# A decoder trunk step on one core: half-width doubling steps of the inverse, and one count moved from ScalarE to VectorE

## The chip, the cores and the metric

The kernel runs on one core of a Trainium2 chip. The metric is the device time of one execution in microseconds, from runs of the same kernel; a profile of one such execution stands beside them. The core has TensorE (matrix products into PSUM), VectorE, ScalarE, POOL and SyncE, each with its own in-order stream of instructions; they meet at semaphores.

## What is computed

One inference step of a hybrid decoder layer for a prompt of 2048 tokens and eight sample tokens. The layer has three parallel mixers (sparse attention with an indexer, gated DeltaNet with four heads, Mamba-2 SSD with eight heads), a cross attention and a gated feed-forward. Two pieces of it matter here. The first is the chunked delta rule, whose chunks need the inverse of a unit lower triangular matrix:

```python
a_mat = jnp.where(strict, jnp.einsum('bhnid,bhnjd->bhnij', kb, k) * decay, 0.0)
t_inv = lax.linalg.triangular_solve(a_mat + eye, eye, left_side=True, lower=True)
u = t_inv @ (v * beta[..., None])
w = t_inv @ (kb * jnp.exp(gc)[..., None])
```

The second is the choice of keys: each query keeps its 256 highest index scores, `vals, idx = lax.top_k(score, 256)` over the visible keys.

## The kernel before

The program runs its stages one behind the other: normalisation and projections, the index scores (`stage_index`), the scan (`stage_scan`), the sparse attention, output projection and cross attention, and the feed-forward. The diff touches the scan and the helper class `Selection`.

`stage_scan` goes over the 16 tiles of 128 tokens. In pass t each engine works on tile t (`here`), prepares tile t+1 (`nxt`) and finishes tile t-1 (`prev`), in an order written out by hand, one list per engine. In that order three strands are interleaved: the delta rule, the SSD scan, and the search for the selection thresholds, which has nothing to do with the tile and only uses free time.

**The inverse.** Per head, T holds the inverse of the 128 x 128 triangle so far (blocks of 2^l on the diagonal), TT its transpose, AT the transposed strict triangle. Level l = 1 to 6 doubles the block. `level_x` forms the product of AT and T into PSUM bank `la`, `masked` on VectorE multiplies it with the mask of the level, which keeps the blocks under the diagonal, and writes X; `level_y` multiplies TT and X into `la`, `update_T` subtracts that from T; `level_yt` multiplies X and TT into `lb`, `update_TT` subtracts that from TT. The last level needs no T. Each product is done for four heads, and each float32 product is two instructions on TensorE, so a group of the trace has eight. VectorE's instructions cover the four heads at once, 128 partitions x 512 elements. X is one buffer, so `masked` of a level waits for the `level_yt` of the level before.

**The selection.** The threshold of each query block is found bit by bit, 32 bits, two a pass (`one`, `two`). A bit needs the number of scores at or above a proposed value for each of 15 blocks of scores. Blocks 0 to HERE-1 are counted on VectorE (`count_here`, compare and add up, 128 x 384, 512, 640), the rest on ScalarE (`count`, Sign with an accumulator, 128 x 768 up to 2048). `take` waits for the counts of a part (blocks 0 to 8, or 9 to 14) and keeps or drops the bit, `propose` writes the next values to try.

Lines named below: L1331 (`level_x`), L1345 (`level_y`), L1351 (`level_yt`) on TensorE; L1004 (`masked`), L1008 (`update_T`), L1012 (`update_TT`), L1131 (the SSD product with its mask, 256 elements), L1121 (an instruction that runs once a pass), L1822 (`count_here`) on VectorE; L1833 (`count`) on ScalarE. L1403 are row sums of the SSD part, 16 products of 128 columns; L1447 its outputs, 16 products of 64 columns; L1313 and L1314 products of keys on 64 rows; L1378 and L1379 the delta rule's outputs, 64 columns; L1281 is `squares`; L997 the memset of the SSD state at the start of the scan; L798 POOL's squares of the first tile.

Of the kernel before, what the change touches and what calls it, by code (L numbers as in the profile page):

```python
# [21 lines left out]
ALU = mybir.AluOpType  # L22
# [5 lines left out]
P = 128  # L28
# [505 lines left out]
def heads(ap, n):  # L534

    return ap.unsqueeze(1).broadcast_to([ap.shape[0], n, ap.shape[1]])
# [4 lines left out]
M_LEV = 5  # L541
# [125 lines left out]
def stage_scan(nc, A, gates, masks, sel):  # L667
# [3 lines left out]
    with Scope(nc, "sn") as s:  # L671
        m = lambda c: masks[:, c]
# [8 lines left out]
        E = s.sb("E", [P, 2, 36])  # L681
        er = s.sb("er", [P, 2, 2, P])
        eb = s.sb("eb", [P, 4])
        dec, decT, Am, T, X = (s.sb(n, [P, 4, P]) for n in ("dec", "decT", "Am", "T", "X"))
        AT = s.sb("AT", [P, 2, 4, P])
        TT = s.sb("TT", [P, 2, 4, P])
        attT = s.sb("attT", [P, 2, 4, P])
# [19 lines left out]
        b_a, b_b, b_c, b_d, b_m, b_1, b_2, b_3 = (s.ps(n, [P, 4 * P]) for n in  # L707
                                                  ("la", "lb", "c", "d", "m", "s1", "s2", "s3"))
        four = lambda bank: bank[:].rearrange("p (h n) -> p h n", n=P)
        eight = lambda bank: bank[:].rearrange("p (h d) -> p h d", d=SP)  # L710
        M_ER, M_G, M_S = 0, 256, 384
        LEV = range(1, 7)
        ph = Steps(s.sem("pe_head"), "sum gates flip kk flipA")
        pl = Steps(s.sem("pe_level"), "x1 y1 yt1 x2 y2 yt2 x3 y3 yt3 x4 y4 yt4 x5 y5 x6 yt5 yt6")
        pt = Steps(s.sem("pe_tail"), "ks vn s o flipo")
# [3 lines left out]
        vl = Steps(s.sem("v_level"), "X1 T1 TT1 X2 T2 TT2 X3 T3 TT3 X4 T4 TT4 X5 T5 X6 TT5 TT6")  # L719
# [22 lines left out]
        with nc.Block() as block:  # L742
# [251 lines left out]
            def _(dve):  # L994
                dve.memset(eps[:], EPS)
                sel.clear(dve)
                dve.memset(H[:], 0.0)  # L997
                dve.memset(S[:], 0.0).then_inc(c_v0, 1)
                dve.wait_ge(c_v0, 1)

                def masked(t, l):
                    pl.wait(dve, t, f"x{l}")
                    pl.wait(dve, *((t, f"yt{l - 1}") if l > 1 else (t - 1, "yt6")))
                    vl.done(dve.tensor_tensor(X[:], four(b_a), heads(m(M_LEV + l), 4), ALU.mult), f"X{l}")  # L1004

                def update_T(t, l):
                    pl.wait(dve, t, f"y{l}")
                    vl.done(dve.tensor_tensor(T[:], T[:], four(b_a), ALU.subtract), f"T{l}")  # L1008

                def update_TT(t, l):  # L1010
                    pl.wait(dve, t, f"yt{l}")
                    vl.done(dve.tensor_tensor(TT[:, t % 2], TT[:, t % 2], four(b_b), ALU.subtract), f"TT{l}")  # L1012

                def norm(t):
                    dve.wait_ge(c_in[t % 2], nth(t))
# [90 lines left out]
                def copy_oT(t):  # L1106
                    pt.wait(dve, t, "flipo")
                    wait(dve, c_oT, 16 * t)
                    vo.done(dve.tensor_copy(oT[:], b_m[:, 0:2 * P].rearrange("p (a n) -> p a n", n=P)), "oT")
# [9 lines left out]
                def ssd_clip(t):  # L1119
                    vq.wait(dve, t, "df1")  # L1120
                    vq.done(dve.tensor_scalar(df[:], df[:], 0.0, None, ALU.min), "neg")  # L1121
# [29 lines left out]
                def ssd_state(t):  # L1151
                    pq.wait(dve, t, "h")
                    gn.wait(dve, t, "Hd")
                    vq.done(dve.tensor_tensor(H[:], H[:], eight(b_2), ALU.add), "H")
# [23 lines left out]
                for t in passes:  # L1178
                    here, nxt, prev = ok(t), ok(t + 1), ok(t - 1)
                    one, two = 2 * t + 1, 2 * t + 2  # L1180
                    if here:
                        masked(t, 1)
                    if prev:
                        right_side(t - 1)
                    if here:
                        ssd_decay(t)
                        update_T(t, 1)
                        sel.count_here(dve, 0)
                    if ok(t - 2):
                        copy_oT(t - 2)  # L1190
                    if here:
                        update_TT(t, 1)
                        ssd_clip(t)
                    if t == 1:
                        dve.wait_ge(c_c, 48)
                    if prev:
                        ssd_out(t - 1)
                    if here:
                        masked(t, 2)
                    if prev:  # L1200
                        new_values(t - 1)
                    if here:
                        sel.take(dve, one - 1, 1)
                        sel.propose(dve, one, 1)
                        update_T(t, 2)
                        sel.count_here(dve, 1)
                    if prev:
                        ssd_yT(t - 1)
                    if nxt:
                        norm(t + 1)  # L1210
                    if here:
                        update_TT(t, 2)
                        ssd_x(t)
                        masked(t, 3)
                        ssd_weigh(t)
                        sel.count_here(dve, 2)
                    if prev:
                        state(t - 1)
                        raw_out(t - 1)
                    if here:  # L1220
                        update_T(t, 3)
                        update_TT(t, 3)
                        sel.take(dve, one, 0)
                    if here and nxt:
                        sel.propose(dve, two, 0)
                    if here:
                        masked(t, 4)
                        ssd_weigh_2(t)
                        ssd_cb(t)
                        ssd_y(t)  # L1230
                    if prev:
                        sum_out(t - 1)
                    if nxt:
                        sel.count_here(dve, 1)
                    if here:
                        update_T(t, 4)
                        sel.take(dve, one, 1)
                    if here and nxt:
                        sel.propose(dve, two, 1)
                    if nxt:  # L1240
                        decays(t + 1)
                        copy_kv(t + 1)
                        clip(t + 1)
                    if here:
                        update_TT(t, 4)
                    if nxt:
                        sel.count_here(dve, 2)
                    if here:
                        masked(t, 5)
                        ssd_state(t)  # L1250
                    if prev:
                        scale_out(t - 1)
                        gate_out(t - 1)
                    if here:
                        update_T(t, 5)
                    if nxt:
                        products_T(t + 1)
                    if nxt:
                        sel.count_here(dve, 0)
                        if t < 0:  # L1260
                            dve.wait_ge(c_goal, 16)
                        sel.take(dve, two, 0)
                        sel.propose(dve, two + 1, 0)
                        products(t + 1)
                    if here:
                        ssd_gate(t)
                        masked(t, 6)
                        update_TT(t, 5)
                    if nxt:
                        copy_AT(t + 1)  # L1270
                    if here:
                        ssd_gate_2(t)
                        update_TT(t, 6)

            @block.tensor
            def _(pe):
# [47 lines left out]
                def level_x(t, l):  # L1324
                    vh.wait(pe, t, "AT")
                    if l == 1:
                        gi.wait(pe, t, "T")
                    else:
                        vl.wait(pe, t, f"T{l - 1}")
                    for h in range(4):  # L1330
                        last = pe.matmul(four(b_a)[:, h], AT[:, t % 2, h], T[:, h], start=True, stop=True)  # L1331
                    pl.done(last, f"x{l}")

                def products_wait(t, l):
# [7 lines left out]
                def level_y(t, l):  # L1342
                    products_wait(t, l)
                    for h in range(4):
                        last = pe.matmul(four(b_a)[:, h], TT[:, t % 2, h], X[:, h], start=True, stop=True)  # L1345
                    pl.done(last, f"y{l}")

                def level_yt(t, l):
                    products_wait(t, l)
                    for h in range(4):  # L1350
                        last = pe.matmul(four(b_b)[:, h], X[:, h], TT[:, t % 2, h], start=True, stop=True)  # L1351
                    pl.done(last, f"yt{l}")

                def from_state(t):
# [103 lines left out]
                for t in passes:  # L1458
                    here, nxt, prev = ok(t), ok(t + 1), ok(t - 1)
# [302 lines left out]
    return score[:, OFF[SEL[n]]:OFF[SEL[n]] + P * (SEL[n] + 1)]  # L1762


HERE, SPLIT = 3, 9
PART = (slice(0, SPLIT), slice(SPLIT, NSEL))


# [2210 lines left out]
```

## Time and profile before

| | |
|---|---|
| runs | 3941.16, 3966.12, 3968.52 us; median 3966.12 |
| profiled execution | 3939.68 us, span of its instructions 3937.9 us |
| busy in the span | TensorE 92%, VectorE 66%, ScalarE 48%, POOL 12% |
| granted clock of TensorE, mean | 0.945 |
| the scan | about 960 to 1665 us of the span |

Times in the trace are microseconds from the start of the span, unless marked ns. A row of a timeline shows start, duration, engine, line, operation, output<-inputs, shape and count, and in brackets how long the engine stood idle before it and what released it. A row of grouped instructions shows the count, then busy us and mean ns of one, then the idle time before them. The granted clock is the share of TensorE's full clock that the chip lets through: 1.00 is 2.4 GHz, 0.50 is 1.2 GHz.

### The profile page before, as it was taken

The page shows a single profiled execution, that of the slowest core. Times are in us where ns is not written, and L with a number is a line of the kernel's source. Part 1 is how long each engine was busy: PE and PEld are TensorE (multiplying, and loading weights), DVE is VectorE, ACT ScalarE, POOL GpSimd, SP SyncE. Part 2 cuts the span into 40 slices and gives each one's busy share as a digit, 9 for nine tenths or more (in the row PEclk, how much of TensorE's full clock was granted, in tenths as well). Part 3 has the DMA queues.
Part 4 walks back from the last instruction along what each step waited for, and adds up shares of the span by engine and source line. Part 5 has one row for each costly group of instructions (what it writes and reads, how often), then busy time and mean ns, then how long its engine had stood idle before and what let it go on. Part 6 is the DMA issues. An engine that isn't in the chain of part 4 may idle for free. (4 is left out here: it accounts for less than half of the span.)

```text
span 3937.9 us, 56148 instructions
## 1 busy us (share of the span) xinstructions
PE 3612.2 (92%) x20463; PEld 3078.6 (78%) x20463; DVE 2614.4 (66%) x4135; ACT 1875.7 (48%) x3089; POOL 474.2 (12%) x392
## 2 busy tenths in 40 slices
PE   8999999787898888869989999899999999989999
PEld 7889999643787777759855555599999999978877
DVE  3234451297789888879727754388788788846566
ACT  5532112386999999746522233243343344422233
POOL 0012221000444444300002300000000000000000
PEclk9999999866899999979989999899999999999999
DMA  3254666521011111051034332157767555548565
GB/s 121 85 190 122 199 188 212 158 44 38 22 52 36 37 52 36 24 150 41 22 135 141 121 106 93 39 186 213 217 197 218 180 187 179 161 156 321 198 256 189
DMA packets 297104, 524.13 MB, mean 133 GB/s; under 512 B 55764, under 2 KB 180108, under 8 KB 287500
## 3 DMA queue, kind: packets, MB, share of 16 engines
q1 hardware_dynamic: 284156, 440.14, 34.0%
q0 software_dynamic: 8064, 69.21, 7.4%
q10 hardware_dynamic: 4640, 11.61, 0.7%
q8 instruction: 144, 2.36, 0.2%
q14 instruction: 100, 0.82, 0.1%
HBM read 408.39 MB, written 182.37 MB: 150 GB/s over the span
## 5 line engine op out<-in xcount | busy, mean ns | idle before, releaser
L156 PE MATMUL all_p_bank<-fu_v_hi,fu_w_hi 128*128 128x344 f32 (+1 forms) x1848 | 593.4, 321 | 25.6 <-DVE fu_w_lo L3235 17.5
L156 PE MATMUL all_p_bank<-fu_v_hi,fu_w_lo 128*128 128x344 f32 (+1 forms) x1848 | 593.1, 321 | 0.0
L156 PE MATMUL all_p_bank<-fu_v_lo,fu_w_hi 128*128 128x344 f32 (+1 forms) x1848 | 592.1, 320 | 0.0
L1833 ACT ACTIVATE sn_junk<-sc_score,sl_nfb 128x768 bf16<-128x768 f32 (+11 forms) x384 | 551.1, 1438 | 1.2 <-DVE sl_nfb L1813 0.9
L156 PEld LDWEIGHTS all_p_bank<-fu_v_hi,fu_w_hi 128*128 128x128 f32 x1848 | 349.1, 189 | 31.5 <-DVE fu_w_lo L3235 22.1
L156 PEld LDWEIGHTS all_p_bank<-fu_v_lo,fu_w_hi 128*128 128x128 f32 x1848 | 349.4, 189 | 0.0
L156 PEld LDWEIGHTS all_p_bank<-fu_v_hi,fu_w_lo 128*128 128x128 f32 x1848 | 349.2, 189 | 0.0
L156 PE MATMUL fp_p_o<-fp_hn_hi,h_w_hi 128*128 128x412 f32 (+1 forms) x840 | 295.9, 352 | 13.9 <-DVE h_hn_lo L464 8.8
L156 PE MATMUL fp_p_o<-fp_hn_hi,h_w_lo 128*128 128x412 f32 (+1 forms) x840 | 294.6, 351 | 0.0
L156 PE MATMUL fp_p_o<-h_hn_lo,h_w_hi 128*128 128x412 f32 (+1 forms) x840 | 294.3, 350 | 0.0
L2714 PE MATMUL mc_p_mix<-wt_w_out,mc_mix 128*128 128x512 f32 x544 | 257.7, 615 | 22.8 <-DMA wt_w_out<-in_w_out 10.0
L3235 DVE TENSOR_TENSOR fu_w_lo<-fu_w,fu_w_hi 128x1024 fp32r<-128x1024 f32 (+1 forms) x197 | 273.8, 1390 | 0.0
L3436 PE MATMUL all_p_bank<-all_hn_lo 128*128 128x512 f32 x836 | 227.9, 392 | 10.8 <-DVE fd_ring_lo L3709 10.8
L434 ACT ACTIVATE fp_raw<-fp_p_o 128x412 f32<-128x412 f32 (+1 forms) x105 | 53.9, 513 | 365.4 <-PE fp_p_o L156 284.9
L3158 ACT ACTIVATE fu_w_hi<-fu_w 128x1024 fp32r<-128x1024 f32 x66 | 70.0, 1061 | 325.9 <-DMA fu_w<-scratch_w_sum 308.2
L2714 PEld LDWEIGHTS mc_p_mix<-wt_w_out,mc_mix 128*128 128x128 f32 x544 | 100.3, 195 | 135.6 <-issue 130.2
L3436 PEld LDWEIGHTS all_p_bank<-all_hn_lo 128*128 128x128 f32 x836 | 158.1, 189 | 44.6 <-DVE fd_ring_lo L3709 11.2
L3239 DVE TENSOR_TENSOR fu_raw<-all_p_bank,fu_raw 128x344 f32<-128x344 f32 (+1 forms) x264 | 128.2, 507 | 79.7 <-PE all_p_bank L156 54.1
L156 PEld LDWEIGHTS fp_p_o<-fp_hn_hi,h_w_hi 128*128 128x128 f32 x840 | 159.1, 189 | 14.5 <-issue 8.9
L1703 ACT ACTIVATE ix_rel<-ix_p_d 128x512 f32<-128x512 f32 (+3 forms) x304 | 147.7, 548 | 27.8 <-PE ix_p_d L1662 18.1
L156 PEld LDWEIGHTS fp_p_o<-fp_hn_hi,h_w_lo 128*128 128x128 f32 x840 | 159.7, 190 | 1.2
L1736 DVE SCALAR_TENSOR_TENSOR sc_score<-ix_rel,ix_ws,sc_score 128x512 f32<-128x512 f32 (+3 forms) x266 | 160.4, 676 | 0.1
(538 smaller groups left out, 8013.3 us busy)
## 6 DMA issues: line engine op xcount, KB each, us to landing
fu_w<-scratch_w_sum SPq DMA_DIRECT2D x264, 256.0 KB, 4.0
fu_w<-in_w_quarter SPq DMA_DIRECT2D x198, 256.0 KB, 3.9
scratch_w_sum<-in_w_quarter POOLq DMA_DIRECT2D x6, 5632.0 KB, 36.6
fd_ring<-scratch_act SPq DMA_DIRECT2D x48, 704.0 KB, 5.5
scratch_down_sum<-in_down_quarter POOLq DMA_DIRECT2D x24, 704.0 KB
all_hn<-scratch_act SPq DMA_DIRECT2D x24, 704.0 KB, 5.9
scratch_conv<-fp_acc SPq DMA_DIRECT2D x14, 1028.0 KB, 6.6
scratch_halves<-fp_acc_lo SPq DMA_DIRECT2D x14, 1024.0 KB, 7.5
```

Source lines behind the costliest of these rows:

```text
L156: last = pe.matmul(out, a, b, start=k == 0, stop=k == n - 1)
L434: act.activation(raw[:, i.u, 3 + at:3 + at + n], ps[:, c, 0:n], ACT.Copy).then_inc(c_raw, 1)
L1703: act.activation(rel[:, at % RING, 0:w], ps[at % RING][:, 0:w], ACT.Relu).then_inc(c_rel, 1)
L1736: ins = dve.scalar_tensor_tensor(dst, rel[:, at % RING, 0:w], ws[:, b, h:h + 1], dst, ALU.mult, ALU.add)
L1833: act.activation(self.junk[0:p, j % 2, 0:w], src, ACT.Sign, bias=self.nfb[0:p, n:n + 1].bitcast(F32), accum_out=self.cnt[0:p, n:n + 1]).th ...
L2714: last = pe.matmul(p_mix[:, c], mix[:, t % 2, k], wo[:, k, bass.ts(c, CHUNK)], start=k == 0, stop=k == KT - 1)
L3158: act.activation(high_of(2), factors(i, 2), ACT.Copy).then_inc(c_hi[2], 1)
L3235: dve.tensor_tensor(low_of(g), factors(i, g), high_of(g).bitcast(F32), ALU.subtract).then_inc(c_lo[g], 1)
L3239: dve.tensor_tensor(dst, a, b, op).then_inc(c_ed, 1)
L3436: last = pe.matmul(out, a[:, f], b[:, f], start=start, stop=stop)
```

## The change

The doubling steps work on the columns that change. Of T these are, in each block of two halves, the columns of the first half; of TT those of the second half. `side` picks them out of an operand in SBUF (pieces of 2^l columns), `packed` puts them side by side in PSUM. The three products of a level then stream 64 columns a head and not 128, with the same weights of 128 columns; the three VectorE instructions cover 256 elements and not 512. X becomes six buffers, one for each level, cleared once at the start; `masked` no longer waits for the `level_yt` of the level before but for that of its own level in the tile before.

HERE goes from 3 to 4: the counts over the block of 768 columns, two a pass, move from ScalarE to VectorE. One stands behind `update_TT` of level 3, the other behind `ssd_state`.

```diff
-        dec, decT, Am, T, X = (s.sb(n, [P, 4, P]) for n in ("dec", "decT", "Am", "T", "X"))
+        dec, decT, Am, T = (s.sb(n, [P, 4, P]) for n in ("dec", "decT", "Am", "T"))
+        X = s.sb("X", [P, 6, 4, P])
...
+        def side(ap, l, u):
+
+            if len(ap.shape) == 2:
+                return ap.rearrange("p (g u j) -> p g u j", u=2, j=1 << l)[:, :, u]
+            return ap.rearrange("p h (g u j) -> p h g u j", u=2, j=1 << l)[:, :, :, u]
+
+        def packed(bank, l):
+
+            return bank[:, 0:2 * P].rearrange("p (h g j) -> p h g j", h=4, j=1 << l)
+
+        def level_mask(l):
+            own = side(m(M_LEV + l), l, 0)
+            return own.unsqueeze(1).broadcast_to([P, 4, own.shape[1], own.shape[2]])
...
+                dve.memset(X[:], 0.0)
...
                 def masked(t, l):
                     pl.wait(dve, t, f"x{l}")
-                    pl.wait(dve, *((t, f"yt{l - 1}") if l > 1 else (t - 1, "yt6")))
-                    vl.done(dve.tensor_tensor(X[:], four(b_a), heads(m(M_LEV + l), 4), ALU.mult), f"X{l}")
+                    pl.wait(dve, t - 1, f"yt{l}")
+                    vl.done(dve.tensor_tensor(side(X[:, l - 1], l, 0), packed(b_a, l), level_mask(l), ALU.mult), f"X{l}")
...
-                    vl.done(dve.tensor_tensor(T[:], T[:], four(b_a), ALU.subtract), f"T{l}")
+                    old = side(T[:], l, 0)
+                    vl.done(dve.tensor_tensor(old, old, packed(b_a, l), ALU.subtract), f"T{l}")
...
-                    vl.done(dve.tensor_tensor(TT[:, t % 2], TT[:, t % 2], four(b_b), ALU.subtract), f"TT{l}")
+                    old = side(TT[:, t % 2], l, 1)
+                    vl.done(dve.tensor_tensor(old, old, packed(b_b, l), ALU.subtract), f"TT{l}")
...
                         update_T(t, 3)
                         update_TT(t, 3)
+                        sel.count_here(dve, 3)
                         sel.take(dve, one, 0)
...
                         masked(t, 5)
                         ssd_state(t)
+                    if nxt:
+                        sel.count_here(dve, 3)
...
-                        last = pe.matmul(four(b_a)[:, h], AT[:, t % 2, h], T[:, h], start=True, stop=True)
+                        last = pe.matmul(packed(b_a, l)[:, h], AT[:, t % 2, h], side(T[:, h], l, 0), start=True, stop=True)
...
-                        last = pe.matmul(four(b_a)[:, h], TT[:, t % 2, h], X[:, h], start=True, stop=True)
+                        last = pe.matmul(packed(b_a, l)[:, h], TT[:, t % 2, h], side(X[:, l - 1, h], l, 0), start=True, stop=True)
...
-                        last = pe.matmul(four(b_b)[:, h], X[:, h], TT[:, t % 2, h], start=True, stop=True)
+                        last = pe.matmul(packed(b_b, l)[:, h], X[:, l - 1, h], side(TT[:, t % 2, h], l, 1), start=True, stop=True)
...
-HERE, SPLIT = 3, 9
+HERE, SPLIT = 4, 9
```

## Rows read from the trace of the kernel before

**Rows 1.** The page's first line.
```profile
span 3937.9 us, 56148 instructions
```
**Rows 2.** VectorE's L1121, once a pass: the group, then starts on the timeline.
```profile
L1121 DVE TENSOR_SCALAR sn_df<-sn_df x16: 682/684/686, 1003.1 to 1632.4; 128x1024 f32<-128x1024 f32 x16
...
1253.29 0.69 DVE L1121 TENSOR_SCALAR sn_df<-sn_df 128x1024 f32<-128x1024 f32 x1
...
1294.53 0.69 DVE L1121 TENSOR_SCALAR sn_df<-sn_df 128x1024 f32<-128x1024 f32 x1
...
1336.79 0.68 DVE L1121 TENSOR_SCALAR sn_df<-sn_df 128x1024 f32<-128x1024 f32 x1
...
1379.66 0.69 DVE L1121 TENSOR_SCALAR sn_df<-sn_df 128x1024 f32<-128x1024 f32 x1
```
**Rows 3.** Windows: length; PE, PEld, DVE, ACT, POOL busy; granted clock; DMA share, GB/s.
```profile
1212.08:1253.30 41.22, 34.99 (x281) 31.27 (x280) 37.98 (x85) 40.23 (x64) 18.10 (x17) 1.00 0.15 42
1206.83:1219.02 12.19, 11.27 (x98) 10.35 (x97) 10.95 (x26) 11.64 (x19) 1.97 (x3) 1.00 0.45 130
1219.02:1225.43 6.41, 6.41 (x45) 5.83 (x45) 5.67 (x15) 6.41 (x8) 3.67 (x5) 1.00 0.01 3
...
1234.24:1248.05 13.81, 9.68 (x87) 8.82 (x88) 12.85 (x28) 13.51 (x23) 7.72 (x7) 1.00 0.04 11
```
**Rows 4.** Waits from 1000 to 1640 us: total us, times, longest us.
```profile
ACT sn_rn L901 <- PE sn_p_d L1281: 12.5, 14, 2.3
...
ACT sn_ysq L949 <- DVE sn_y L1164: 7.0, 13, 1.9
...
DVE sn_X L1004 <- PE sn_p_lb L1351: 4.6, 4, 1.9
```
**Rows 5.** Windows of the granted clock in two passes (columns as in rows 3).
```profile
1300.00:1319.50 19.50, 16.92 (x131) 14.54 (x130) 18.47 (x39) 19.47 (x31) 10.18 (x11) 1.00 0.09 28
1320.00:1326.30 6.30, 6.30 (x32) 6.30 (x32) 6.06 (x16) 6.30 (x10) 1.95 (x2) 0.50 0.07 21
...
1347.20:1350.20 3.00, 3.00 (x15) 2.91 (x15) 1.48 (x5) 3.00 (x5) 0.20 (x1) 0.50 0.00 0
```
**Rows 6.** TensorE's timeline ahead of these two falls.
```profile
1316.70 0.37 PE L1313 MATMUL sn_p_c<-sn_qk 64*128 64x128 f32 x1 [1.17 <-DVE sn_kv L1025]
...
1319.37 1.79 PE L1345 MATMUL sn_p_la<-sn_X,sn_TT 128*128 128x128 f32 x8 [1.40 <-DVE sn_X L1004]
...
1343.74 0.43 PE L1378 MATMUL sn_p_c<-sn_S,sn_qg 64*128 64x64 f32 x2
...
1346.28 0.43 PE L1379 MATMUL sn_p_d<-sn_vn,sn_attT 128*128 128x64 f32 x2
```
**Rows 7.** TensorE's timeline: sixteen products, at clock 1.00 twice, then at 0.50.
```profile
1206.83 1.95 PE L1403 MATMUL sn_p_s<-cs_masks,mx_gates 128*128 128x128 f32 x16
...
1237.90 1.90 PE L1447 MATMUL sn_p_s<-sn_xdt,sn_df 128*128 128x64 f32 x16
...
1320.95 3.51 PE L1447 MATMUL sn_p_s<-sn_xdt,sn_df 128*128 128x64 f32 x16
```
**Rows 8.** Groups by shape, 1000 to 1640 us: VectorE, then ScalarE.
```profile
L1004 DVE TENSOR_TENSOR sn_X<-sn_p_la,cs_masks 128x512 f32<-128x512 f32 x92 | 63.0, 685 | 27.8 <-PE sn_p_la L1331 23.0 <-PE sn_p_lb L1351 4.6
...
L1822 DVE TENSOR_SCALAR_CACHE_REDUCE sn_low<-sc_score,sl_fb 128x640 bf16<-128x640 f32 x30 | 26.1, 869 | 0.0
L1822 DVE TENSOR_SCALAR_CACHE_REDUCE sn_low<-sc_score,sl_fb 128x512 bf16<-128x512 f32 x31 | 22.9, 737 | 0.0
...
L1131 DVE TENSOR_TENSOR sn_cb<-sn_p_s,cs_masks 128x256 f32<-128x256 f32 x15 | 6.2, 417 | 0.0
...
L1833 ACT ACTIVATE sn_junk<-sc_score,sl_nfb 128x768 bf16<-128x768 f32 x30 | 27.6, 920 | 0.1
```
**Rows 9.** The start of the scan on VectorE's and POOL's timelines.
```profile
967.79 0.48 DVE L997 MEMSET sn_H<- 128x512 f32 x1
...
971.39 1.04 POOL L798 TENSOR_TENSOR sn_sq<-sn_qkv 128x512 f32<-128x512 f32 x1 [267.26 <-DMA sn_qkv<-scratch_conv]
```

## The prediction

> **What bounds the kernel now.** I read the page first, for the span that the sum is made against: 3937.9 us [rows 1]; the execution's own time is 3939.68 us, so 1.8 us lie around the span. That is 26 us below the median of the three runs shown (3966.12) and 1.5 us below the fastest of them (3941.16); a measurement of this kernel can tell about 1% (some 40 us) from no change. The diff touches the scan alone. The starts of one instruction that runs once in a pass give its pace: sixteen starts from 1003.1 to 1632.4 us, fifteen steps, a mean of 41.95 us; the step from 1253.29 to 1294.53 is an undisturbed one, 41.24 us [rows 2]. So what the change is worth is sixteen times what it does to a pass, and 1 us in a pass is 16 us of the span.
>
> Then the busy times of one undisturbed pass of 41.22 us [rows 3]: ScalarE 40.23, VectorE 37.98, TensorE 34.99, POOL 18.10. Three engines are nearly full. The list of waits says how they hang together: ScalarE waits for TensorE's `squares` 12.5 us and for VectorE's y 7.0 us in the whole scan [rows 4], about 1.2 us a pass; the reader is to see that ScalarE has almost no slack, and that the ring of TensorE and VectorE (products, mask, products, subtraction, six times) is what it waits for.
>
> Last I read the granted clock. In the scan it is not steady: 1.00 (2.4 GHz) in a stretch of 19.5 us, 0.50 (1.2 GHz) in the next 6.3, and 0.50 again for 3 us in the next pass [rows 5]. From 1040 to 1620 us I count ten such falls. Before five of them TensorE had done the sixteen key products of L1313 and L1314 on 64 rows and had waited before and behind them (1.17 and 1.40 us); before four it had done the sixteen output products of L1378 and L1379, 64 columns each [rows 6]; before one it stood at the seam of two passes. No fall comes in the middle of the level products, which are 128 columns wide and stand on either side of these places. And while the clock is down, the sixteen 64-column products of L1447 run back to back from 1320.95 to 1324.46 us without bringing it up [rows 5, 7]; it rises behind 128-column level products.
>
> **The change part by part, at today's clock.** Level instructions on VectorE: 6 masks, 5 T, 6 TT, 17 a pass, each from 512 to 256 elements a partition. The mask takes 685 ns at 512; a PSUM product with a mask at 256 takes 417 [rows 8]. 17 x 0.268 = 4.6 us less on VectorE. The strided side of the operand has no row; its bounds are this halving and no gain at all, and I take the halving, because the 256-element row is the same operation with PSUM and a mask.
>
> Level products on TensorE: 17 groups of eight instructions, 136 in a pass, from 128 to 64 moving columns, still with 128 columns of weights each. Sixteen products of 64 columns take 1.90 us (L1447), sixteen of 128 columns 1.95 (L1403), both at the full clock [rows 7]. So the halving gives 0.05 us a group at most: the loads of the weights set the pace. I take nothing.
>
> The count over 768 columns: two a pass leave ScalarE, at 920 ns each with the next one starting as the accumulator is read: 2 x 0.92 = 1.8 us less. Two come to VectorE: 737 ns at 512 columns, 869 at 640, so 869 + 132 = 1.00 us at 768, the reading of the sum partly under the next instruction: 2 us more [rows 8]. Net on VectorE 4.6 - 2.0 = 2.6 us less. No queue is passed by a DMA: nothing that SP or POOL issues moves. `take` of part 0 now waits for four counts of VectorE's own and five of ScalarE (three and six before); behind it on VectorE stand `propose` and the next mask, and for `propose` ScalarE's next counts. The wait that grows is for VectorE's own instructions just in front, in order, and costs no more than these.
>
> Six buffers for X instead of one: the mask no longer waits for the TT product of the level before. That wait is 4.6 us in four cases of the whole scan [rows 4], so at most 5 us come of it; I cost it at nothing. The clearing of X is a new memset of 3072 elements before anything else in the scan starts: the one of 512 takes 0.48 us, so about 2.9. The others wait for its semaphore, but POOL's first instruction, on which the first products hang, stands until the DMA of `qkv` has landed at 971.39 us, 3 us behind the end of that memset [rows 9]: hidden by that load; uncovered it would be 3 us, once.
>
> Sum at today's clock: ScalarE gives 1.8 us a pass and VectorE more, so a pass falls by 1.8, and by 2.6 if VectorE's lead also removes ScalarE's waits: 29 to 42 us in sixteen passes, 3898 to 3911 us.
>
> **What the halving does to the clock.** This is where I leave that sum. After the change all 136 level products are what L1447 is now: 64 columns streamed behind a full load of weights. Today they are the wide work between the two places where the clock falls; then they are more of what stands in those places. A product's price at the low clock is in the rows: L1447, 3.51 us against 1.90, 0.85 us more for each us of TensorE's work [rows 7]. What share of a pass goes to the low clock has no row. The lower bound is today's (ten short stretches in fourteen passes), the upper the whole pass. I choose by place. From the output products to the sums (1219.02 to 1225.43 us) and from the key products over the seam to the row sums L1403 (1234.24 to 1248.05) the pass is made of 64-row, 64-column and level products; between them stand L1403, `squares`, the sums, the flips and the 256-column products, which stay wide. TensorE is busy 6.41 and 9.68 us in these two stretches [rows 3], 16.1 together. Of the third, from L1403 to the output products (11.27 us busy), the later part is level and 64-column products again; I take a quarter of it, 2.8 us. (16.1 + 2.8) x 0.85 = 16.1 us more. The waits in the first two, 13.81 - 9.68 = 4.1 us, go, since the others then run ahead of TensorE. So a pass takes 41.2 + 16.1 - 4.1 = 53.2 us, 11.25 over the mean of 41.95; TensorE bounds it, and what ScalarE and VectorE gain is worth nothing there. 16 x 11.25 = 180 us: 3939.7 + 180 = 4120 us.
>
> Its own bounds: the longer of the two stretches alone, 9.68 x 0.85 - 4.1 = +4.1, a pass of 45.3 and 3994 us; the whole of the third stretch too (11.27 us busy in 12.19 [rows 3], 0.9 of waits), (16.1 + 11.3) x 0.85 - 5.0 = +18.3, a pass of 59.5 and 4220 us. All of TensorE's work at the low clock, 35.0 x 0.85 - 6.2 = +23.5, would be 4300 us.
>
> **The rivals.** *The clock stays as it is, and the other side wins.* It needs the low stretches to follow from waits and not from narrow products: TensorE's waits of 1.1 to 1.4 us stand beside the key products [rows 6], and these get shorter as VectorE does. For it: five of ten falls have such waits. Against it: at the output products TensorE doesn't wait at all and the clock falls, and L1447 without a wait does not lift it. Time: 3911, at best 3898 us. It decides from the point where the granted clock, over whole passes, stays above 0.9. The Trainium skill has this rule: its page "TensorE: Matmul & The Clock Gate", section "HAM oscillation — how this bites in real kernels", lays the fall to idle gaps between bursts of matmuls. By that rule nothing would fall more often here and 3911 us would stand; this trace, with falls behind products run without a gap, bears it out only in part.
>
> *The clock falls more often, but at today's price.* The pass with a fall at the key products takes 42.26 us, the one with a fall at the output products 42.87, against 41.24 [rows 2, 5]: 1.0 and 1.6 us, since part of the delay is hidden. With both in each pass: 41.2 - 1.8 + 1.0 + 1.6 = 42.0 us, as now: 3941 us. For it: these are measured prices. Against it: they are so low because dense products follow and lift the clock; these are the ones that get narrow.
>
> *The halving doesn't come on VectorE*, if pieces of two elements at level 1 or four at level 2 are read no faster than whole rows. Then VectorE has 38 + 2 = 40 us of work in a pass [rows 3, 8] and is the next bound: a pass between 41 and 43, 3940 to 3970 us. The low clock would come on top.
>
> **How the numbers follow.** Low clock in half of TensorE's work: 0.65. Falls at today's price: 0.15. Clock unchanged: 0.16. No halving on VectorE: 0.04. The predicted time is that of the likeliest, 4120 us, its own range 3994 to 4220. The range for 8 times in 10 takes in the two cases near 3911 and 3941 and leaves out the far ends: 3905 to 4220 us. Faster by over 1% is only the far end of the unchanged clock, with fewer falls than today: 0.09. Within 1%: the rest of it (0.07), most of today's price (0.12) and half of the last (0.02): 0.21. Slower by over 1%: 0.70.
>
> **What would show it.** In the changed kernel's profile: mask, T and TT at about 0.41 us; counts of 768 on VectorE at 1.0 us; L1345, L1351 and L1331 with 64 columns at today's pace when the clock is 1.00; passes of about 53 us; the granted clock of the scan well under 0.9, low behind the output and key products and through the level products; VectorE and ScalarE waiting for TensorE. If the clock stays at 1.00 in most of the scan and its passes take 39 to 40 us, the step about the clock was wrong, and the sum at today's clock holds. If the clock falls and the passes stay near 42, the price was.

## The result, and the profile of the changed kernel

| | before | changed |
|---|---|---|
| median of 16 runs each | 3959.44 us (3940.80 to 3973.80) | 3982.19 us (3966.96 to 4021.20) |
| ratio of the medians | | 1.0062, interval 1.0041 to 1.0083 |
| profiled execution, its span | 3939.68, 3937.9 us [rows 1] | 3970.04, 3968.3 us |
| a pass of the scan, mean | 41.95 us [rows 2] | 44.04 us |
| granted clock of the execution | 0.945 | 0.924 |

So the change costs 0.6%, 23 us by the medians, within the 1% that was called no change; 4120 us was forecast, 180 us more than the profiled execution of the kernel before. The direction is the one forecast, its size an eighth. The profiled execution of the kernel before is one of its quick ones, 20 us under the median of its runs, so passes held against its 41.95 us overstate a loss and understate a gain. In the changed kernel the lines shift: the pass marker L1121 is now L1140, `masked`, `update_T`, `update_TT` are L1021, L1026, L1031, `level_x`, `level_y`, `level_yt` are L1353, L1367, L1373, the row sums L1425, the 64-column SSD outputs L1469, `squares` L1303, the key products L1335 and L1336, the delta rule's outputs L1400 and L1401, the 256-column products L1454.

The marker instruction of the changed kernel, the view of one line (minimum, median, maximum in ns, first and last start), against [rows 2]:

```profile
L1140 DVE TENSOR_SCALAR sn_df<-sn_df x16: 684/686/687, 1005.1 to 1665.7; 128x1024 f32<-128x1024 f32 x16
```

(1665.7 - 1005.1) / 15 = 44.04 us a pass, 2.09 more than before; the fifteen steps make 31.3 us, and the spans differ by 3968.3 - 3937.9 = 30.4: the first marker comes 2.0 us later than before, and what lies behind the last one is 2.9 us shorter. The windows of the changed kernel, columns as in [rows 3]: a whole pass, three stretches in it, the scan.

```profile
1266.83:1311.27 44.44, 42.11 (x280) 38.61 (x280) 35.03 (x88) 38.42 (x60) 18.10 (x17) 0.81 0.14 40
1277.70:1281.10 3.40, 3.40 (x15) 3.04 (x14) 2.07 (x8) 3.40 (x6) 0.00 (x0) 0.51 0.00 0
1281.10:1294.80 13.70, 12.00 (x96) 10.41 (x95) 13.03 (x27) 13.06 (x23) 8.12 (x7) 1.00 0.01 1
1294.80:1308.45 13.65, 13.35 (x66) 13.14 (x66) 7.93 (x25) 9.94 (x17) 5.51 (x4) 0.50 0.04 11
1000.00:1680.00 680.00, 631.42 (x4273) 576.16 (x4273) 536.18 (x1332) 592.73 (x906) 272.91 (x259) 0.84 0.13 36
```

Against [rows 3] the roles have turned round: TensorE is busy 42.11 of 44.44 us, VectorE and ScalarE have 9 and 6 us to spare. The granted clock is 0.84 over the scan. Each pass has two low stretches, one of 3.4 us behind the output products and one of 10.2 or 13.7 us over the seam of two passes. Their lengths, read off the record of the clock between the first and the last marker, add up to 221.5 us of 660.6, 33.5%; before it was 57.8 of 629.3, 9.2%. This is the "low share" below. Of the fifteen stretches at the seam ten are 10.2 us long and five 13.7. The seam on TensorE's timeline (columns as in [rows 2], in brackets the idle time before and its releaser):

```profile
1291.23 1.10 PE L1367 MATMUL sn_p_la<-sn_X,sn_TT 128*128 128x64 f32 x8 [0.87 <-DVE sn_X L1021]
1292.17 1.95 PE L1469 MATMUL sn_p_s<-sn_xdt,sn_df 128*128 128x64 f32 x16
1295.10 1.94 PE L1353 MATMUL sn_p_la<-sn_T,sn_AT 128*128 128x64 f32 x8 [0.98 <-DVE sn_T L1026]
1296.84 1.92 PE L1373 MATMUL sn_p_lb<-sn_TT,sn_X 128*128 128x64 f32 x8
...
1304.38 3.72 PE L1425 MATMUL sn_p_s<-cs_masks,mx_gates 128*128 128x128 f32 x16
1307.89 1.28 PE L1367 MATMUL sn_p_la<-sn_X,sn_TT 128*128 128x64 f32 x8
1309.01 1.07 PE L1303 MATMUL sn_p_d<-sn_sq,cs_masks 128*128 128x512 f32 x2
1309.92 1.00 PE L1373 MATMUL sn_p_lb<-sn_TT,sn_X 128*128 128x64 f32 x8
```

A level group of eight takes 1.92 to 1.94 us here and 1.00 at the full clock; the row sums, 128 columns wide, take 3.72 against 1.95 [rows 7], and only behind them is the clock back. Who pays shows in the list of waits of the changed kernel over the scan (total us, times, longest us), against [rows 4]:

```profile
...
ACT sn_rn L917 <- PE sn_p_d L1303: 72.8, 15, 5.3
...
DVE sn_X L1021 <- PE sn_p_la L1353: 49.5, 29, 2.5
...
DVE sn_df L1135 <- PE sn_p_s L1425: 37.3, 16, 2.4
```

ScalarE waits for `squares`, the first thing behind the low stretch, 4.9 us a pass (72.8 / 15); before it was 0.9.

### The profile page after: what moved, and what is told of

Its sections match the earlier page's. It is cut to its first block and busy times, and to the rows that moved or that the text cites. A ratio compares the mean times of both kernels' runs of the same rounds, so it can differ in the third digit from the quotient of the medians.

```text
span 3968.3 us, 56144 instructions
## 1 busy us (share of the span) xinstructions
PE 3679.7 (93%) x20463; PEld 3149.7 (79%) x20463; DVE 2576.1 (65%) x4200; ACT 1847.1 (47%) x3025; POOL 471.6 (12%) x392
## 5 line engine op out<-in xcount | busy, mean ns | idle before, releaser
L1855 ACT ACTIVATE sn_junk<-sc_score,sl_nfb 128x896 bf16<-128x896 f32 (+10 forms) x352 | 521.6, 1484 | 8.4 <-DVE sl_nfb L1835 4.3
L3458 PEld LDWEIGHTS all_p_bank<-all_hn_lo 128*128 128x128 f32 x836 | 158.1, 189 | 45.0 <-DVE fd_ring_lo L3731 11.4
```

The lines of the kernel that those rows point to most:

```text
L1855: act.activation(self.junk[0:p, j % 2, 0:w], src, ACT.Sign, bias=self.nfb[0:p, n:n + 1].bitcast(F32), accum_out=self.cnt[0:p, n:n + 1]).th ...
L3458: last = pe.matmul(out, a[:, f], b[:, f], start=start, stop=stop)
```

## The experiments

All times stand against runs of the kernel before made on the same chip beside them; the ratio is that of the medians, with its 95% interval. Pass and low share are those of the profiled execution; the profiled executions also differ in what lies behind the last marker, by up to 22 us among these kernels, which the pass does not hold.

| kernel | columns of level products | VectorE | 768 counted on | us | ratio | pass us | low share |
|---|---|---|---|---|---|---|---|
| before | 128 | full | ScalarE | 3959.44 to 3967.36 | 1 | 41.95 | 9% |
| count alone | 128 | full | VectorE | 3951.71 | 0.9984 (0.9963 to 1.0004) | 43.01 | 17% |
| halving alone | 64 | half | ScalarE | 3956.79 | 1.0004 (0.9982 to 1.0026) | 42.01 | 22% |
| the change | 64 | half | VectorE | 3982.19 | 1.0062 (1.0041 to 1.0083) | 44.04 | 34% |
| VectorE's halving alone | 128 | half | ScalarE | 3908.59 | 0.9868 (0.9840 to 0.9896) | 39.88 | 9% |
| change, TensorE wide | 128 | half | VectorE | 3904.04 | 0.9864 (0.9835 to 0.9892) | 39.74 | 6% |

**The two parts, each alone.** In the first the counts go back, in the second the inverse is that of the kernel before and only the counts move.

```diff
-                        sel.count_here(dve, 3)
...
-                    if nxt:
-                        sel.count_here(dve, 3)
...
-HERE, SPLIT = 4, 9
+HERE, SPLIT = 3, 9
```

> Half-width level steps as in the change, but the count over 768 columns stays on ScalarE (three blocks counted on VectorE). Theory of the clock (half-width level products let TensorE's clock fall in a longer stretch of each pass, and TensorE then sets the pace): the granted clock of the scan stays near 0.83, low in some 13 us around the seam and 3 us at the output products of a pass; passes near 44 us; time as the changed kernel's, 15 to 30 us over before. Rival (the two counts of 768 columns in VectorE's order delay its ring with TensorE): without them VectorE only gains 4.6 us a pass, passes of 39 to 41 us, 15 to 40 us under before.

> Level steps at full width as before, only the count over 768 columns moved to VectorE. Theory of the clock: granted clock of the scan near 0.95 as before; VectorE, nearly full before, gets 2 us more in a pass and ScalarE loses 1.8, so a pass of 42 to 44 us: 0 to 30 us over before, by VectorE and not by the clock. Rival (the counts are what made the changed kernel slower): the whole of its loss comes back here, 20 us or more over before, with a clock near 0.95.

Neither part alone changes the time by more than its interval, both together lose. Both expectations missed: the halving alone was to be 15 to 30 us over the kernel before, or 15 to 40 under it, and is 5 us under (3956.79 against 3961.75 beside it); the count alone was to be 0 to 30 us over with the clock as before, and is 10 us under with a low share nearly twice as large. Both parts raise the low share, by different ways. With the counts moved and the products 128 wide, most falls are those at the key products, as before, but there are more of them, and the wait in front of them has grown: 1.84 us in most passes, where in the kernel before it is 1.17 to 1.20 in all thirteen passes from 1100 us on, with a fall or without (TensorE's timeline of the count-alone kernel, then a pass of the kernel before that has no fall there):

```profile
1236.07 0.37 PE L1316 MATMUL sn_p_c<-sn_qk 64*128 64x128 f32 x1 [1.84 <-DVE sn_kv L1025]
...
1238.74 2.08 PE L1348 MATMUL sn_p_la<-sn_X,sn_TT 128*128 128x128 f32 x8 [1.41 <-DVE sn_X L1004]
1240.61 3.52 PE L1450 MATMUL sn_p_s<-sn_xdt,sn_df 128*128 128x64 f32 x16
```
```profile
1234.24 0.37 PE L1313 MATMUL sn_p_c<-sn_qk 64*128 64x128 f32 x1 [1.18 <-DVE sn_kv L1025]
```

From 1060 us on, in the count-alone kernel, all twelve passes with a wait of 1.52 to 1.86 us there have a fall at it and the two with 1.38 and 1.41 us have none; before, with 1.17 to 1.20 us, it is five of the thirteen.

With the halving alone the falls are the two of the changed kernel, but not in each pass: apart from the first and the last, three lengths take turns, 42.46 us (with the seam's stretch alone), 44.04 (with both) and 39.79 (with the 3.4 us one alone).

**TensorE wide, VectorE half.** The products stream all 128 columns into the whole bank, as before; VectorE reads only the half that changes, out of the full bank. The lines are written here as they come out; in the kernel a list WIDE names the levels that are wide, here all six.

```diff
-    vl.done(dve.tensor_tensor(side(X[:, l - 1], l, 0), packed(b_a, l), level_mask(l), ALU.mult), f"X{l}")
+    vl.done(dve.tensor_tensor(side(X[:, l - 1], l, 0), side(four(b_a), l, 0), level_mask(l), ALU.mult), f"X{l}")
...
-    last = pe.matmul(packed(b_a, l)[:, h], AT[:, t % 2, h], side(T[:, h], l, 0), start=True, stop=True)
+    last = pe.matmul(four(b_a)[:, h], AT[:, t % 2, h], T[:, h], start=True, stop=True)
```

(`update_T`, `update_TT`, `level_y` and `level_yt` in the same way.)

> The changed kernel, but TensorE's level products stream all 128 columns as before; VectorE still works on half of them, reading its columns out of the full bank. Theory of the clock: the granted clock of the scan is 0.95 or more, passes of 39 to 40 us, 30 to 45 us under before (about 3915 us). Rival (the moved counts, or the strided half-width operands of VectorE, delay the ring): the pass stays at 43 to 44 us with a high clock, 15 to 30 us over before.

3904.04 us: faster than both kernels, 1.4% under the one before (ratio 0.9864, 0.9835 to 0.9892). The pass is as expected, the time is not: 58 us under the kernel before where 30 to 45 were said. The level products have twice the columns of the change to stream, and the kernel is 3982.19 - 3904.04 = 78 us quicker. Windows of this kernel, the scan and one pass without a fall, and the seam on its timeline:

```profile
1000.00:1600.00 600.00, 540.21 (x4158) 484.61 (x4158) 525.30 (x1299) 576.97 (x887) 269.66 (x254) 0.97 0.14 40
...
1201.40:1240.96 39.56, 35.06 (x281) 31.32 (x280) 35.57 (x89) 38.33 (x60) 18.10 (x17) 1.00 0.15 44
```
```profile
1224.64 1.16 PE L1379 MATMUL sn_p_la<-sn_X,sn_TT 128*128 128x128 f32 x8 [0.87 <-DVE sn_X L1027]
1225.64 1.90 PE L1481 MATMUL sn_p_s<-sn_xdt,sn_df 128*128 128x64 f32 x16
...
1228.86 1.13 PE L1365 MATMUL sn_p_la<-sn_T,sn_AT 128*128 128x128 f32 x8 [1.33 <-DVE sn_T L1032]
1229.83 1.06 PE L1385 MATMUL sn_p_lb<-sn_TT,sn_X 128*128 128x128 f32 x8
```

Laid beside the seam of the changed kernel: the same order, the same 64-column outputs between, a first wait of 0.87 us in both and a second one of 1.33 here against 0.98 there. Here the waits are no shorter, and the clock stays at 1.00; there it is 0.50.

**Width, or reading in pieces?** The wide kernel differs from the change in one more thing: its moving operands are read in one piece, not in pieces of 2^l columns. So the change once more, 64 columns wide, read in one piece.

```diff
-    last = pe.matmul(packed(b_a, l)[:, h], AT[:, t % 2, h], side(T[:, h], l, 0), start=True, stop=True)
+    last = pe.matmul(b_a[:, h * 64:h * 64 + 64], AT[:, t % 2, h], T[:, h, 0:P // 2], start=True, stop=True)
```

> The changed kernel (3982 us, pass 44.04 us, 33% of its passes low) with the moving operands of the level products read as the first 64 columns of each head in one piece, and not as the pieces of 2^l columns; weights, widths, groups, waits and VectorE's instructions stay. The columns are not the ones that the inverse needs: the inverse and all that follows from it is left wrong, and the time is that of the same instructions. If the width of the products brings the clock down, nothing changes: pass 43.5 to 44.5 us, low share 28 to 36%, 3970 to 3995 us. If the reading in pieces does (it is the other thing in which the variant with wide products differs), the passes come near that variant's 39.74 us: low share under 12%, 3900 to 3925 us.

3984.77 us, ratio 1.0066 (1.0031 to 1.0101), pass 44.30, low share 35%: the change over again. It is the width. (This kernel leaves the true inverse out: the instructions are those of the change, the numbers in them are not.)

**Where the narrow products stand.** Levels 1, 5 and 6 (around the seam) wide and 2 to 4 narrow, and the complement. WIDE holds the levels that are done as in the kernel with TensorE wide; the others are those of the change.

```diff
+        WIDE = (1, 5, 6)
```
```diff
+        WIDE = (2, 3, 4)
```

> The changed kernel, with full-width products at levels 1, 5 and 6 alone, those that stand around the seam of two passes. Theory of the clock: the long low stretch at the seam (10 to 14 us a pass) goes, at most the 3 us at the output products stay; clock of the scan 0.92 to 0.97, passes of 39.5 to 41 us, 15 to 40 us under before. If instead the clock follows the amount of narrow work in a pass wherever it stands, about half of the low time stays: clock near 0.89, passes near 42.5 us.

> As the changed kernel, but TensorE's products of levels 2 to 4 stream all 128 columns; levels 1, 5 and 6 stay at 64. It is the complement of the run with levels 1, 5 and 6 wide (pass 40.71 us, 3922 us). If what counts is where the narrow products stand, the long low stretches of 10 to 14 us at the seam of two passes stay, those behind the output products mostly go, a pass takes 42.0 to 43.5 us and the time is 3945 to 3970 us. If only the number of narrow products counts, it is half as in the other run: pass about 40.7, 3922 us, and low stretches of about 15% of the scan.

Levels 1, 5, 6 wide: 3922.14 us, ratio 0.9920 (0.9885 to 0.9954), pass 40.71, low share 15%, and no stretch begins at the seam. Levels 2 to 4 wide: 3964.11 us, ratio 1.0007 (0.9989 to 1.0025), pass 43.47, low share 34%. Both have about half of the products narrow (9 and 8 of the 17 groups), so the place decides, not the number. Windows of the second kernel, two seams and what lies between, then one low stretch of the first, which begins behind its output products at 1224.40, and what follows:

```profile
1247.90:1261.60 13.70, 12.89 (x64) 12.49 (x64) 8.55 (x25) 10.87 (x19) 5.97 (x5) 0.50 0.04 11
1261.60:1288.80 27.20, 25.52 (x201) 22.52 (x200) 24.51 (x60) 25.08 (x39) 9.72 (x11) 1.00 0.20 59
1288.80:1305.80 17.00, 17.00 (x85) 16.76 (x84) 10.81 (x29) 13.24 (x21) 8.36 (x7) 0.50 0.03 10
```
```profile
1224.40:1241.50 17.10, 17.10 (x69) 14.72 (x68) 9.48 (x27) 12.55 (x21) 5.20 (x5) 0.50 0.00 0
1241.50:1309.60 68.10, 61.52 (x502) 55.56 (x500) 61.21 (x153) 65.40 (x100) 31.65 (x30) 1.00 0.18 51
```

The stretches of 17.0 and 17.1 us have no idle time of TensorE in them at all. The first kernel has a 17.1 us stretch in four of its first six passes, and afterwards only stretches of 3.4 us, in passes of 38.86 (none) and 40.3 us (one): the order of work alone does not say which pass falls. The 17.1 us stretches were not expected. Like the 3.4 us stretch of the change, they hold the four 256-column products behind the outputs; but there the gate sums that follow run at the low clock, and in the change at the full one. The kernel with levels 1, 5 and 6 wide, then the change:

```profile
1227.10 2.02 PE L1466 MATMUL sn_p_s<-sn_H,sn_cv 128*128 128x256 f32 x4
...
1232.04 0.80 PE L1332 MATMUL sn_p_d<-cs_masks,mx_gates 128*128 128x128 f32 x2
```
```profile
1278.26 2.02 PE L1454 MATMUL sn_p_s<-sn_H,sn_cv 128*128 128x256 f32 x4
...
1282.29 0.49 PE L1326 MATMUL sn_p_d<-cs_masks,mx_gates 128*128 128x128 f32 x2
```

**What the count is worth at a clean clock.** The wide kernel with the count of 768 columns back on ScalarE, and with that of 896 on VectorE too (HERE 3 and 5).

```diff
-                        sel.count_here(dve, 3)
...
-                    if nxt:
-                        sel.count_here(dve, 3)
...
-HERE, SPLIT = 4, 9
+HERE, SPLIT = 3, 9
```
```diff
                         sel.count_here(dve, 3)
+                        sel.count_here(dve, 4)
...
                         sel.count_here(dve, 3)
+                        sel.count_here(dve, 4)
...
-HERE, SPLIT = 4, 9
+HERE, SPLIT = 5, 9
```

> The variant with all level products wide and VectorE's instructions halved (pass 39.74 us, 3904 us), with the count of 768 columns back on ScalarE. If ScalarE is again the bound there, its 1.8 us a pass come back in part or whole: pass 40.5 to 41.5 us, 3917 to 3933 us, and the low stretches stay under 10% of the scan. If VectorE's halving alone carries the gain, the pass stays at 39.7 us and the time at 3900 to 3908 us.

> The same variant with the counts of the block of 896 columns on VectorE too: about 2 us a pass less on ScalarE, 2 x 1.13 = 2.3 us more on VectorE. If ScalarE alone bounds the pass, it falls from 39.74 to about 38 us and the time to 3876 to 3885 us. If the ring of TensorE and VectorE bounds it by now, the pass stays between 39.5 and 41.5 us and the time between 3900 and 3930 us. A clock that falls more often would show as low stretches above 10% of the scan.

HERE 3: 3908.59 us, ratio 0.9868 (0.9840 to 0.9896), pass 39.88, within 0.14 us of HERE 4. HERE 5: 3920.67 us, ratio 0.9899 (0.9872 to 0.9927), pass 40.52. Windows from 1050 to 1600 us: the kernel before, then HERE 3, then HERE 5:

```profile
1050.00:1600.00 550.00, 479.03 (x3615) 430.97 (x3614) 492.39 (x1080) 524.44 (x822) 235.06 (x222) 0.95 0.14 41
```
```profile
1050.00:1600.00 550.00, 500.80 (x3811) 447.64 (x3810) 448.28 (x1140) 548.58 (x863) 254.71 (x237) 0.96 0.15 42
```
```profile
1050.00:1600.00 550.00, 498.76 (x3743) 447.70 (x3743) 491.92 (x1225) 492.27 (x742) 240.62 (x231) 0.95 0.14 41
```

With HERE 3 ScalarE is busy 548.58 of 550 us and bounds the pass at 39.8; with HERE 4 it has 1.2 us a pass to spare (38.33 of 39.56 in the pass shown above), and yet the pass is no shorter than 39.56; with HERE 5 no engine is above 91%, and a pass without a low stretch takes 40.67 where it takes 39.56 with HERE 4. That fits a ring of products and VectorE's steps that stands at 39.6 and gets longer with what VectorE has to do; it fits too that a pass without a fall takes 38.86 us with levels 2 to 4 narrow. No run takes the ring apart, so it is argued, not shown. For HERE 3, 3917 to 3933 us was wrong, since there I had expected ScalarE to bound HERE 4 too; the other branch, a pass of 39.7 us and 3900 to 3908 us, came out within 0.6 us of its edge.

**More work for TensorE.** The change, with one useless product of 256 columns ahead of each group of `level_yt`.

```diff
+    pe.matmul(b_b[:, 2 * P:4 * P], X[:, l - 1, 0], TT[:, t % 2, 0:2], start=True, stop=True)
```

> The changed kernel (3982 us, pass 44.04 us) with useless work added: in front of each group of transposed level products TensorE forms one product of 256 columns into an unused half of the bank, six a pass, about 2.6 us of TensorE's time a pass at the full clock. If narrow products in a row bring the clock down, wide work between them keeps it up in some passes: low stretches well under the 33% of the changed kernel, a pass of 41.5 to 43.5 us and 3940 to 3970 us, less than without the added work. If TensorE's work as such bounds the kernel, or the reading of the operand in pieces, it only adds: pass 45.5 to 46.7 us, 4005 to 4025 us.

3991.49 us, ratio 1.0079 (1.0051 to 1.0106): between the two expectations. The mean pass is 45.24 us, but behind the first single passes run from 40.73 to 49.07, and the low share is 33% as without the addition. A wide product beside each group of eight narrow ones does not hold the clock up; the run does not decide more.

## Why the prediction came out as it did

**Right: the costs at today's clock.** Groups of the changed kernel over the scan (count, then busy us, mean ns of one, idle time before):

```profile
L1021 DVE TENSOR_TENSOR sn_X<-sn_p_la,cs_masks 128x256 f32<-128x256 f32 x93 | 38.9, 418 | 49.5 <-PE sn_p_la L1353 49.5
L1031 DVE TENSOR_TENSOR sn_TT<-sn_TT,sn_p_lb 128x256 f32<-128x256 f32 x93 | 38.6, 416 | 20.7 <-PE sn_p_lb L1373 19.5
L1026 DVE TENSOR_TENSOR sn_T<-sn_T,sn_p_la 128x256 f32<-128x256 f32 x78 | 32.3, 415 | 6.2 <-PE sn_p_la L1367 6.2
L1844 DVE TENSOR_SCALAR_CACHE_REDUCE sn_low<-sc_score,sl_fb 128x768 bf16<-128x768 f32 x31 | 31.1, 1002 | 0.0
```

415 to 418 ns against the 417 taken, 1002 against 1.00 us: the halving comes in full, pieces of two columns too, and the rival without it is out. That rival was also added up wrongly: passes of 41 to 43 us make 3924 to 3957 us on the prediction's own base, not 3940 to 3970. The sum at today's clock, 3898 to 3911 us, is near what the wide kernel shows: its profiled execution took 3897.73 us, 42 us under that of the kernel before, the far end of the 29 to 42 forecast; by the medians it is 58 us, more than the sum. Its split was wrong: VectorE's halving alone (HERE 3) gives 41.95 - 39.88 = 2.07 us a pass with ScalarE's work unchanged, since ScalarE's idle time in 550 us falls from 25.6 to 1.4; the moved count, costed at 1.8, gives 0.14 more.

**Wrong, but small: the memset as hidden.** It takes 2.62 us against the estimate of 2.9, but it is not covered. POOL's first instruction is now released by the memsets and not by the DMA [rows 9], and ScalarE, which the prediction did not follow here, waits behind them for `propose` before its first count (the changed kernel on VectorE, POOL and ScalarE, then ScalarE's first count in the kernel before):

```profile
968.19 2.62 DVE L1014 MEMSET sn_X<- 128x3072 f32 x1 [0.59 <-issue]
```
```profile
971.03 1.04 POOL L814 TENSOR_TENSOR sn_sq<-sn_qkv 128x512 f32<-128x512 f32 x1 [267.75 <-DVE sn_S L1015]
```
```profile
972.20 1.04 ACT L1855 ACTIVATE sn_junk<-sc_score,sl_nfb 128x896 bf16<-128x896 f32 x1 [4.06 <-DVE sl_nfb L1825]
```
```profile
968.92 0.93 ACT L1833 ACTIVATE sn_junk<-sc_score,sl_nfb 128x768 bf16<-128x768 f32 x1
```

The counts start 3.3 us later, one count fewer gives part of it back, and the first marker comes 2.0 us later (1005.1 against 1003.1), once; in the count-alone kernel, without the memset, it comes at 1002.9.

**Right: that narrow level products bring the clock down, and that TensorE then bounds the pass.** The change and the wide kernel differ by width alone once the reading in pieces is ruled out, and lie 4.30 us a pass apart. That TensorE bounds the pass is read from its 42.11 busy us of 44.44 and from ScalarE's waits for it. The sixteen runs of the change speak the same way: the execution of 3966.96 us had a mean clock of 0.926, that of 3989.99 had 0.919, that of 4021.20 had 0.907.

**Wrong: the share of a pass that goes low.** The step that failed is "I choose by place", with its term (16.1 + 2.8) x 0.85 = 16.1 us a pass: it measured 7.0. By place:

- Output products to sums, 6.41 us of TensorE's work put down as low. Measured: 3.4 us on the clock. Behind the outputs stand four 256-column products (L1454) and the gate sums of 128 columns, and from 1281.10 us on the clock is 1.00 although narrow level products stand between. I had named the 256-column products as wide and still counted the stretch around them as low. That these products end the stretch is not shown: they themselves run at the low clock (2.02 us), and with levels 1, 5 and 6 wide the same work stayed low for 17.1 us in four passes.
- Key products to row sums, 9.68 us of work. Measured: 10.2 or 13.7 us on the clock, 11.4 in the mean of fifteen seams, which hold some 6.0 us of full-clock work. The fall does not come at the key products, as it did before [rows 6], but behind the 64-column outputs L1469 or the level products that follow them.
- The quarter of the third stretch, 2.8 us: nothing.

221.5 / 15 = 14.8 us a pass are low. A level group is 1.9 times as long there, as are the row sums (3.72 / 1.95), so the 14.8 us hold 7.8 us of full-clock work and lose 7.0 us. The price per us of work, 0.85, was nearly right (0.9); the amount was 7.8 and not 18.9. These are estimates, as if TensorE were busy throughout (it was for 13.35 of 13.65 us in the seam shown). With the rest put in as measured: TensorE's idle time falls from 6.2 us in the undisturbed pass [rows 3] to 3.0 a pass (550 - 512.88 in 12.4 passes of 44.35, by the line below), -3.2 where -4.1 was said; the narrow groups take 0.85 less at the full clock (17 x 0.05, taken as nothing). 41.24 + 7.0 - 0.85 - 3.2 = 44.2 us, against 44.04 measured.

```profile
1050.00:1600.00 550.00, 512.88 (x3458) 466.81 (x3459) 435.93 (x1081) 478.83 (x735) 225.72 (x214) 0.84 0.14 39
```

The prediction's own lower bound, the longer of the two stretches alone with a pass of 45.3 us and 3994 us, came nearest to what happened, in part by luck: it loses 8.2 us and gains 4.1, where the runs show 7.0 lost in two stretches and 3.2 and 0.85 gained. 3982 us lies below that bound, and inside the range of 3905 to 4220 us only because the range also takes in the rivals; "within 1%", which came out, had 0.21 against 0.70 for slower by more.

**The rivals.** "Clock unchanged" is out by the granted clock, 0.84. Its rule, that of the Trainium skill's page "TensorE: Matmul & The Clock Gate", section "HAM oscillation — how this bites in real kernels", lays the falls to idle gaps. The count-alone kernel points the way of that rule, though the gaps are shorter than the DMA waits of 3 to 5 us in that section's example: the wait at the key products grew to 1.84 us and the low share nearly doubled, from 9% to 17%. In the kernel before, the waits that the prediction counted for this rival stand in all thirteen passes from 1100 us on, with a fall or without, so they do not by themselves say which pass falls. The rule disagrees where only the width differs: the seam with waits of 0.87 and 1.33 us kept its clock, the one with 0.87 and 0.98 lost it. "Falls more often at today's price" (42.0 us, 3941) came nearer than my choice, but its price is not today's: a pass with both stretches takes 44.35 us against 39.56 in the wide kernel without one, 4.8 us, where 2.6 was said. The stretch at the output products has its old price (44.04 - 42.46 = 1.6 us with the halving alone); what is left, some 3.2 us where 1.0 was said, is the seam's, whose stretch lasts 11.4 us in the mean, while the five falls at the key products before lasted 6.8.

**Open.** Why the count on VectorE, worth nothing with wide products, costs 2.0 us a pass with narrow ones (42.01 to 44.04; 0.6% of the time by the ratios, some 1.4 us a pass). The traces show that with it each pass has both stretches and without it two of three have each of them; what decides whether a given pass falls, and what ends a low stretch, none of these runs isolates. So it also stays open why the stretches were as short as they were.

## What to carry to other kernels

A narrower product need not be a cheaper one: with the same 128 columns of weights to load, the eight of a level take 1.00 us at 64 columns and 1.06 at 128. The saving on the engine that reads the result can be had without narrowing the product: let TensorE write the full width and let VectorE read only the half that it needs, here 3904 us instead of 3982. When part of a dense engine's stream is made lighter, look at the granted clock of the stretches around it, place by place and over many passes: the place of the narrow work, not its amount, sized the loss here, and how long each place stays low had to be measured.

## What was not expected of the hardware

- A low stretch outlasted the narrow work: the row sums of 128 columns behind the seam ran at the low clock to their end (3.72 us), and with levels 1, 5 and 6 wide the clock stayed at 0.50 for 17.1 us in which TensorE was busy throughout, 256-column products included.
- VectorE reads half of a PSUM bank in pieces of 2 to 64 columns out of the full width as fast as packed. Groups of the wide kernel over the scan:

```profile
L1027 DVE TENSOR_TENSOR sn_X<-sn_p_la,cs_masks 128x256 f32<-128x256 f32 x91 | 38.0, 417 | 13.2 <-PE sn_p_la L1365 13.2
L1037 DVE TENSOR_TENSOR sn_TT<-sn_TT,sn_p_lb 128x256 f32<-128x256 f32 x90 | 37.2, 413 | 15.8 <-PE sn_p_lb L1385 15.8
```

413 and 417 ns, against 416 and 418 from the packed bank.
- One order of work gave different passes within one execution: 39.79, 42.46 and 44.04 us in turn with the halving alone.
